# A convolution over phases and a mixer in three stages, in a fused gMLP and Conformer encoder layer

## What was changed

The mixer becomes three stages over all 16 tiles: first z_b and the GLU of all four groups; then z_v, z_u, the spatial gating, the convolution and its layer norm, interleaved; then stage_F for all tiles, and after it the SwiGLU part, whose units are as before. The normed input of all 2,048 tokens stays on the chip in the second half of the residual tile, so 8 of the 16 tiles of x are read a second time ahead of stage_F.

In the convolution a token is 16 q + r with phase r. The scratch tensor holds [channel, phase, q], and one load brings 8 channels x 16 phases to the 128 partitions. A block of 8 channels is then three products (lags of q), each with 128 values of q by 128 channel-and-phase columns: the data are the stationary side and a weight of 128x128, mostly zeros, is the moving side. There are 64 such blocks, in 16 banks of four; each bank begins with a product of 3 rows that adds the bias. VectorE expands the weights (build_cw, 8 calls of 8 instructions). The output has q on the partitions, so stage_E1 is gone; ScalarE copies each bank to cbuf, reading by channel and writing 32 channels of each phase 2,048 bytes apart. The GLU product reads its inputs by phase (a stride of 16 elements) and writes runs of q.

The core of the diff:

```diff
+QH = NQ + 2
+LAGS = 3
...
-    h_v = h_d.rearrange("(b c) t -> c b t", c=32)
+    h_v = h_d.rearrange("(b c) r q -> (c r) b q", c=8)
...
+        ZB_BANKS = [(2, 3), (4, 5)]
+        ZV_BANKS = [2, 3]
...
+            def store_h(k):
+                sp.wait_ge(s["v_gluh"], 1)
+                sp.wait_ge(s["v_glu"], glu_of(NG - 1, k) + 1)
+                sp.dma_start(out=h_d[128 * k:128 * k + 128, :, :], in_=stag[:, k, :, :]).then_inc(s[f"d_st{k}"], 16)
+
+            def load_h(k):
+                sp.wait_ge(s[f"d_st{k}"], 16)
+                sp.dma_start(out=hT[:, 16 * k:16 * k + 16, :], in_=h_v[:, 16 * k:16 * k + 16, :]).then_inc(s[f"d_hs{k}"], 16)
...
+            sp.dma_start(out=grow[:], in_=rows_d[:, D:2 * D]).then_inc(s["d_g2"], 16)
+            sp.wait_ge(s["p_zu"], 4 * NG)
+            for t in range(8, NT):
+                sp.dma_start(out=xres[:, t, :], in_=x_v[:, t, :]).then_inc(s[f"d_xr{(t - 8) // 4}"], 16)
+            for t in range(NT):
                 transpose_tile(1 + NT + t)
...
-            def conv(g, k):
-
-                b = k % 2
+            def conv(u):
+
+                b = CV_BANKS[u % 2]
                 wait_bank(b)
-                pe.wait_ge(s["v_cw"], 1)
-                pe.wait_ge(s[f"d_hs{k // 2}"], 64 * (g + 1))
-                for q in range(QUADS):
-                    for j in range(4):
-                        ins = pe.matmul(bank(b)[32 * j:32 * j + 32, :], lhsT=cw[:, (4 * k + j) * QUADS + q, :],
-                                        rhs=hs[:, 4 * k + j, 28 - 4 * q:28 - 4 * q + 512],
-                                        start=(q == 0), stop=(q == QUADS - 1), tile_position=(0, 32 * j))
+                pe.wait_ge(s["v_cw"], u // 2 + 1)
+                pe.wait_ge(s[f"d_hs{u // 4}"], 16)
+                pe.matmul(bank(b), lhsT=onesb[0:3, :], rhs=brow[0:3, 32 * u:32 * u + 32].unsqueeze(2).broadcast_to([3, 32, NR]),
+                          start=True, stop=False)
+                for i in range(4):
+                    for lag in range(LAGS):
+                        ins = pe.matmul(bank(b)[:, 128 * i:128 * i + 128], lhsT=hT[:, 4 * u + i, 2 - lag:2 - lag + NQ],
+                                        rhs=cw[(u // 2) % 2][:, ((u % 2) * 4 + i) * LAGS + lag, :, :],
+                                        start=False, stop=(i == 3 and lag == LAGS - 1))
                 ins.then_inc(s["p_cv"], 1)
-                held[b] = (s["a_cT"], 4 * g + k + 1)
...
-                        conv(g, k)
-                    stage_E1(g)
-                    z_b(i, 1)
-                    z_b(i, 2)
-                    stage_E2(g)
...
+            for g in range(1, NG):
+                for j in range(4):
+                    pe.wait_ge(*dma_T(tile_of(4 * g + j)))
+                for k in range(4):
+                    z_b(g, k)
...
+            for j in range(4):
+                z_v(2, j)
+                conv(12 + j)
+            z_u(2, 0)
+            z_u(2, 1)
+            spatial(2, 0)
+            spatial(2, 1)
+            z_u(2, 2)
+            spatial(2, 2)
+            stage_E2(0)
+            z_u(2, 3)
+            spatial(2, 3)
+
+            z_v(3, 0)
+            z_v(3, 1)
+            stage_E2(1)
+            z_v(3, 2)
+            z_v(3, 3)
+            z_u(3, 0)
+            z_u(3, 1)
+            spatial(3, 0)
+            spatial(3, 1)
+            stage_E2(2)
+            z_u(3, 2)
+            spatial(3, 2)
...
+            stage_F(0, 0)
+            stage_F(1, 0)
+            stage_E2(3)
+            stage_F(0, 1)
+            stage_F(1, 1)
+            for t in range(2, NT):
+                stage_F(t)
+
+            for ui in range(NU):
                 for c in range(PORTIONS[UNITS[ui][0]]):
                     gate_up(ui, c)
-                    if c < 4 and ui < NU - 1:
+                    if ui >= 1 and c < 4 and ui < NU - 1:
...
-            def evacuate_conv(g, k):
-                act.wait_ge(s["p_cv"], 4 * g + k + 1)
-                act.activation(out=cT[g % 2][:, k, :], in_=bank(k % 2), func=AF.Identity,
-                               bias=cpk[:, C_CB + k:C_CB + k + 1], scale=1.0).then_inc(s["a_cT"], 1)
+            def evacuate_conv(u):
+                act.wait_ge(s["p_cv"], u + 1)
+                if u == 0:
+                    for k in range(4):
+                        act.wait_ge(s[f"d_st{k}"], 16)
+                    act.wait_ge(s["v_bias"], 1)
+                act.copy(out=cbuf[:, :, 32 * u:32 * u + 32].rearrange("p r c -> p c r"),
+                         in_=bank(CV_BANKS[u % 2]).rearrange("p (c r) -> p c r", r=NR)).then_inc(
+                    s["a_cT"], 1)
...
             def silu_conv(g, k):
                 lo = 512 * (k % 2)
                 act.wait_ge(s["p_E2"], 4 * g + 2 * (k // 2) + 2)
-                if g >= 1:
-                    act.wait_ge(s["p_F"], 4 * g)
-                act.activation(out=yTb[:, k, :], in_=bank16(E2_BANKS[k])[:, lo:lo + 512], func=AF.Silu,
+                act.activation(out=yTb[:, k, :].rearrange("p (q r) -> p r q", r=NR)[:, 4 * g:4 * g + 4, :],
+                               in_=bank16(E2_BANKS[k])[:, lo:lo + 512].rearrange("p (j q) -> p j q", j=4), func=AF.Silu,
                                scale=cpk[:, C_LG + k:C_LG + k + 1], bias=cpk[:, C_LB + k:C_LB + k + 1]).then_inc(s["a_si"], 1)
...
-            def glu(m, b):
+            def glu(g, k):
+                m = glu_of(g, k)
                 dve.wait_ge(s["a_th"], m + 1)
                 dve.wait_ge(s["p_zb"], 2 * m + 2)
-                if m >= 4:
-                    _, done, value = staging(m)
-                    dve.wait_ge(done, value - 16)
-                dve.scalar_tensor_tensor(out=staging(m)[0], in0=sig[m % 2], scalar=1.0, in1=bank(b), op0=ALU.add,
+                dve.scalar_tensor_tensor(out=stag[:, k, :, 2 + 32 * g:34 + 32 * g],
+                                         in0=sig[m % 2].rearrange("p (q r) -> p r q", r=NR), scalar=1.0,
+                                         in1=bank(ZB_BANKS[m % 2][1]).rearrange("p (q r) -> p r q", r=NR), op0=ALU.add,
                                          op1=ALU.mult).then_inc(s["v_glu"], 1)
...
+            def build_cw(i):
+
+                if i == 0:
+                    dve.wait_ge(s["d_we"], 16)
+                    for n in range(NT - 3, NT + 1):
+                        dve.wait_ge(*dma_T(n))
+                if i >= 2:
+                    dve.wait_ge(s["p_cv"], 2 * i - 2)
+                for c in range(8):
+                    ins = dve.tensor_scalar(out=cw[i % 2][:, :, c, :], in0=wexp[:, 24 * i:24 * i + 24, :],
+                                            scalar1=cpk[:, C_C8 + c:C_C8 + c + 1], scalar2=0.5, op0=ALU.mult, op1=ALU.mult)
+                ins.then_inc(s["v_cw"], 1)
...
             def c_stats(t):
-                b = E1_BANKS[t % 4]
-                dve.wait_ge(s["p_E1"], t + 1)
-                step(dve.bn_stats(out=bnc[t % 2], in_=bank(b)))
+                dve.wait_ge(s["a_cT"], 16)
+                step(dve.bn_stats(out=bnc[t % 2], in_=cbuf[:, t, :]))
                 after_small()
                 dve.bn_aggr(out=mvc[:, 2 * t:2 * t + 2], in_=bnc[t % 2]).then_inc(s["v_cst"], 1)
 
```

More of the change, by code:

```diff
@@ L126, in build_program @@
[L126 to L130, removed]
-        wsT = sb([128, 4, 128], BF16)
[L132 to L136, removed]
+        o_x = region(65536)
+        xres = place(o_x, [128, NT, D], F32)
@@ new lines, in build_program @@
+        xsT = place(o_x + 32768, [128, 8, TOK], BF16)
+        o_ya = region(16384)
+        yaT = place(o_ya, [128, 4, TOK], BF16)
+        xring = [place(o_ya + 4096 * i, [128, D], F32) for i in range(4)]
+        o_wb = region(16384)
+        wb_f = place(o_wb, [128, 4 * 2048], BF16)
+        wb = place(o_wb, [128, 4, 8, 256], BF16)
+        wout = place(o_wb, [128, 8, D], BF16)
+        o_wv = region(16384)
+        wv_f = place(o_wv, [128, 4096], BF16)
+        wv = place(o_wv, [128, 8, 512], BF16)
@@ L137, in build_program @@
+        grow = place(o_cw + 4096, [128, D], F32)
+        wexp = sb([128, 64 * LAGS, NR], BF16)
+        cn = [sb([128, 512], BF16) for _ in range(4)]
+        wsT = sb([128, 4, 128], BF16)
+        brow = sb([128, 512], BF16)
         o_v = region(8192)
@@ L159, in build_program @@
[L159 to L164, removed]
+        tmp = sb([128, 512], F32)
+        uT = [sb([128, 512], F32) for _ in range(2)]
+        cpk = sb([128, C_END], F32)
+        identb = sb([128, 128], BF16)
+        onesb = sb([128, 128], BF16)
+        biasT = sb([128, 4, 128], F32)
@@ L325, in sync_program @@
+            for t in range(NT):
                 transpose_tile(1 + NT + t)
[L326 removed]
+            for n in range(2 * NT - 3, 2 * NT + 1):
                 sp.wait_ge(*dma_T(n))
@@ L434, in pool_program @@
+            gp.wait_ge(s["p_zb"], 32)
+            gp.dma_start(out=wout, in_=wout_d.rearrange("c p n -> p c n")).then_inc(s["d_wout"], 16)
+            for t in range(12):
+                v_rsqrt(t)
```

(184 more changed lines are left out.)

739 lines of the change are left out of this document (283 added, 456 removed), and 7 rows, old and new, of the table SEMS.

## What the kernel has to compute

```python
xn = rms_norm(h, norm1_g)
z = jnp.einsum('bsd,de->bse', xn, w_in)
z_a, z_b = z[..., :2 * A_WIDTH], z[..., 2 * A_WIDTH:]

u, v = jnp.split(jax.nn.gelu(z_a), 2, axis=-1)
v = layer_norm(v, ln_g, ln_b)                    # then by blocks of 128 positions, 4 heads
sg = jnp.einsum('hij,bnjhc->bnihc', w, vb) + b_s.T[None, None, :, :, None]
y_a = u * sg.reshape(bsz, s, A_WIDTH)

a, g = jnp.split(z_b, 2, axis=-1)
c = a * jax.nn.sigmoid(g)
c = depthwise_causal_conv(c, conv_w) + conv_b    # 31 taps, each channel by itself
y_b = jax.nn.silu(layer_norm(c, ln_g, ln_b))

h = h + jnp.einsum('bse,ed->bsd', jnp.concatenate([y_a, y_b], -1), w_out)
h = h + swiglu(rms_norm(h, norm2_g), w_gate, w_up, w_down)
y = rms_norm(h, final_norm_g)
```

## Where the time went without the edit

| what | value |
|---|---|
| time of the kernel, median of 2 runs | 711.24 us (710.77 to 711.7) |
| time of the profiled execution | 710.55 us |
| its span on the slowest core (5) | 709.0 us |
| spans of the 8 cores | 704.1 to 709.0 us |
| granted TensorE clock by core | 0.994 to 0.999 |
| TensorE matmul (PE) busy | 683.6 us, 96% |
| VectorE (DVE) busy | 308.6 us, 44% |
| ScalarE (ACT) busy | 184.7 us, 26% |
| GpSimd (POOL) busy | 92.3 us, 13% |
| chain that ended last: PE, DMA | 82%, 12% |
| matmuls of gate_up (L592) | 1408, 316.5 us busy |
| matmuls of down (L605 and L620) | 704, 163.9 us busy |

### Its profile

One profiled execution on the slowest core, in us unless ns is written; L12 is line 12 of the kernel. 1 busy time (PEld: TensorE's weight loads), 2 busy tenths in 40 slices (PEclk: granted clock), 3 DMA queues, 4 the chain that ended last, 5 costly groups with the idle time before them and its releaser, 6 DMA issues.

```text
span 709.0 us, 11082 instructions; the slowest of 8 cores (704.1 to 709.0 us)
## 1 busy us (share of the span) xinstructions
PE 683.6 (96%) x3696; PEld 316.1 (45%) x3696; DVE 308.6 (44%) x372; ACT 184.7 (26%) x303; POOL 92.3 (13%) x214
## 2 busy tenths in 40 slices
PE   4997999999999999999999999999999999999996
PEld 1443544544544544444444444444444444444442
DVE  2567256356464254433323333233333333356535
ACT  3442463463353341111111111111111111132313
POOL 2222233233302310100100000100010000011101
PEclk9999999999999999999999999999999999999999
DMA  8999973197169654392540000730007300022212
GB/s 191 173 220 216 177 144 58 35 211 119 39 120 157 109 78 87 77 158 49 80 96 3 1 1 0 115 64 1 0 4 116 60 0 1 1 90 89 104 76 118
DMA packets 52184, 61.00 MB, mean 86 GB/s; under 512 B 32002, under 2 KB 42370, under 8 KB 51108
## 3 DMA queue, kind: packets, MB, share of 16 engines
q1 hardware_dynamic: 46340, 36.45, 21.8%
q0 software_dynamic: 5648, 23.60, 20.8%
q10 hardware_dynamic: 144, 0.26, 0.1%
HBM read 66.03 MB, written 10.52 MB: 108 GB/s over the span
## 4 chain that ended last, share of the span: by engine, by line
PE 82%; DMA 12%; issue 2%; ACT 1%; SPq 1%; DVE 1%; POOL 1%; DVEq 0%; ACTq 0%; POOLq 0%
PE psall L592 43%; PE psall L605 19%; PE psall L472 5%; PE psall L530 4%; PE psall L574 4%; DMA arena<-arena 3%; DMA arena<-x 2%; PE psall L517 2%; PE psall L620 2%; DMA arena<-w_in 2%; DMA arena<-w_up 2%; DMA h_scratch<-arena 1%; PE psall L545 1%; DMA arena<-bsb 1%; PE psall L496 1%
## 5 line engine op out<-in xcount | busy, mean ns | idle before, releaser
L592 PE MATMUL psall<-arena 128*128 128x512 bf16 x1408 | 316.5, 379 | 1.0 <-DMA arena<-w_up 0.8
L592 PEld LDWEIGHTS psall<-arena 128*128 128x128 bf16 x1408 | 137.5, 98 | 167.3 <-issue 2.1
L605 PE MATMUL psall<-arena 128*128 128x512 bf16 x640 | 149.9, 379 | 0.0
L987 DVE TENSOR_TENSOR arena<-arena,psall 128x512 bf16<-128x512 f32 x88 | 60.5, 688 | 192.4 <-PE psall L592 184.3
L813 ACT ACTIVATE arena<-psall 128x512 f32<-128x512 f32 x88 | 52.3, 595 | 315.7 <-PE psall L592 315.7
L993 DVE TENSOR_TENSOR arena<-arena,psall 128x1024 f32<-128x1024 f32 x72 | 87.9, 1221 | 83.2 <-PE psall L605 83.2
L605 PEld LDWEIGHTS psall<-arena 128*128 128x128 bf16 x640 | 62.6, 98 | 75.5
L730 ACT ACTIVATE arena<-arena 128x1024 bf16<-128x1024 f32 (+2 forms) x50 | 52.0, 1041 | 104.4 <-DVE arena L979 43.6
L472 PE MATMUL psall<-arena 128*128 128x512 bf16 x256 | 58.1, 383 | 0.0
L344 POOL TENSOR_SCALAR arena<-arena 128x1 f32<-128x1 f32 (+1 forms) x80 | 21.4, 267 | 277.8 <-ACT arena L730 207.8
L574 PE MATMUL psall<-arena 128*128 128x512 bf16 x256 | 55.9, 379 | 0.0
(11 more groups left out here) (73 smaller groups left out, 315.2 us busy)
## 6 DMA issues: line engine op xcount, KB each, us to landing
arena<-h_scratch SPq DMA_DIRECT2D x32, 270.0 KB, 7.2
arena<-x SPq DMA_DIRECT2D x16, 512.0 KB, 10.8
y<-arena SPq DMA_DIRECT2D x15, 512.0 KB, 2.6
arena<-w_gate POOLq DMA_DIRECT2D x9, 512.0 KB, 9.6
arena<-w_up POOLq DMA_DIRECT2D x9, 512.0 KB, 12.3
arena<-w_in POOLq DMA_DIRECT2D x3, 1024.0 KB, 18.1
arena<-w_down POOLq DMA_DIRECT2D x3, 1024.0 KB, 8.9
arena<-w_down POOLq DMA_DIRECT2D x2, 1280.0 KB, 19.1
```

Source lines behind the costliest of these rows:

```text
L592: ins = pe.matmul(bank(bk), lhsT=wt[:, 1024 * c + 128 * dc:1024 * c + 128 * dc + 128], rhs=hnT[g][:, dc, :], start=(dc == 0), stop=(dc == 7))
L605: ins = pe.matmul(bank(bk + hf), lhsT=actT[ui % 2][:, c, 128 * j:128 * j + 128], rhs=wdb[p % 2][:, 1024 * c + 512 * hf:1024 * c + 512 * hf ...
L987: dve.tensor_tensor(out=actT[ui % 2][:, c, :], in0=sl[m % 2], in1=bank(PU_BANKS[m % 2]), op=ALU.mult).then_inc(s["v_act"], 1)
```

## Timing with the edit

The edit cost 12.8% of the run time.

The changed kernel takes 802.69 us (median of 11 runs) against 710.64 us before (10 runs): a ratio of 1.128, 95% interval 1.126 to 1.130. In some executions of every kernel the cores of one die or of both show a lower clock and the time is longer; all ratios and differences here leave these out, and without them the changed kernel took 801.53 us (7 of the 11 runs), 91 us more than before.

A forecast was written before the change was run, and what follows sets the result against it. TensorE was taken to bound the kernel where the change acts, with the DMA engines full in both early stretches. From 711 us, 14 us of TensorE work less and 8 us of waits more gave 705 us, range 692 to 720.

The forecast's parts named there:

- The time given back in waits: Mixer: TensorE waits in the first stage, second stage and ahead of the output projection, 8 us in the sum.
- The work removed from TensorE: Mixer: 36.2 us out; 14 to 22 us of products and 3.5 us of bias products in; net 11 to 18, say 14.
- The first stage, priced by volume: Last group needs x and 2 MB of weights, some 51 us; TensorE there at about 62 us; idle stays or grows 3 us.
- VectorE's weight expansions as the second stage's limit: Second stage: 64 expansions of about 0.41 us, 26 us, make VectorE about as full as TensorE; some 3 us of waits.
- the case for the other side: Expansions, strided GLU reads and evacuations at half rate: 30 us of waits, 727 us; slower by over 2% had chance 0.15.
- The wait ahead of the output projection: Last layer norm, turn and SiLU covered by two half tiles only; some 2 us more of waits.

## Review

### Why the prediction was wrong

The forecast was 705 us, from 692 to 720, with a chance of 0.15 for slower by over 2%. Measured were 801.5 us (802.7 over all runs), 91 us above the kernel before and over 80 us above the range's upper end. The work saved was forecast well, 14 us against 16.6 us. The time given back in waits was forecast as 8 us and was 86 us of idle time of TensorE, with 22 us of slower products on top; this is the term that failed.

**The main cause.** TensorE, 96% busy before, has stretches without work in the new mixer: its idle time went from 25.4 to 111.1 us, and 73.7 us of it stand in two places. First, the SiLU of the convolution writes bf16 values with a stride of 16 elements, to bring the tokens from phase order back to their own order. It took 2579 ns in place of 787 ns, 16 times, and late in the second stage and at the start of the third TensorE waited 42.5 us for ScalarE. With that write alone made contiguous the instruction took 775 ns, these waits 22.2 us and the kernel 775.75 us: 26 us of the 91. Second, the first stage uses up a token group of z_b in about 14 us at the full rate (64 products of 218 ns), while the transposes of the next group's input are issued late and share the DMA engines with weight loads: TensorE waited 31.2 us for them, against 4.3 us before. Holding the weight loads back alone gave 783.32 us (18.2 us less) and cut the last transpose from 14.07 to 3.07 us; scaling the four tiles ahead of the GLU work alone gave 788.28 us (13.3 less); with the contiguous write in place both together gave 20 us. Third, the layer norm can begin only when all channels of all tokens are convolved, so its chain of statistics, GpSimd, normalization and turn has little other work of TensorE beside it: leaving the statistics out on top of the three edits (write, order and loads) gave 10 us more, 745.14 us. These three causes are 56 of the 91 us. A fourth lies on the same chain: with the three edits, and with gelu in place of the SiLU so that ScalarE changes no table there, the kernel took 750.3 and 750.9 us in place of 755.6, about 5 us less.

**Point by point.**

- The work removed from TensorE, the old convolution and the float32 turns for 192 products and 16 bias products: forecast 36.2 us out and 18 to 26 us in, 14 us net. Measured 19.6 us in, 16.6 us net. This step held.
- The first stage, priced by volume: 51 us of DMA for what the last group needs, TensorE there at 62 us, so 3 us of waits more. This step failed. What it needed was not the volume in all but one chain, the scaling and the transpose of each group's fourth tile; the transpose took 11 and 14 us with weight loads beside it, and 5 and 3 us with the loads held. The DMA engines were at 0.98 and 0.92 in those two waits and at 0.47 and 0.40 in the working stretches ahead of them, so a sum of bytes over the whole stage could not show it. The count had the transposes' number and no time for one of them.
- VectorE's weight expansions as the second stage's limit, 3 us or, at worst, most of 30 us. This step failed. They took 314 ns each and not 410 (the price was taken from an instruction with a float32 input, and theirs is bf16), and with 48 of the 64 left out, on top of the three edits, the kernel took 753.7 against 755.6 us, on one run.
- The strided operands. The sum had no term for them, and the case for the other side named the GLU reads and the evacuations at half the rate. Those took 1018 against 686 ns and 1050 against 689 ns. The one that counted, the SiLU's strided write at 3.3 times its old duration, was in neither. No run undid the GLU's reads or the evacuation's write, so their share of the 91 us is not known; TensorE waited 2.4 us for a GLU product in the changed kernel, 6.2 us with the three edits, and not at all before.
- The wait ahead of the output projection: forecast 2 us more, measured 10.3 + 8.9 us, and still 4.1 + 3.1 us with the contiguous write; 16.5 us of waits for the turns ahead of it, left with the three edits, were in no term. The mechanism (two half tiles as the only cover) was right, its size was not.
- The clock. The sum took idle time as its own length. In the stretches where TensorE was half idle its granted clock was 0.59 to 0.84, and TensorE's work took 22 us more than at the old rates. That it is all the clock's is argued from where it stands and not from a run, but by this estimate a microsecond of wait cost about 1.3 us.

On the strided writes the Trainium skill, SBUF — State Buffer, section "Door 1: The DMA port swizzle", states that SBUF has lines of 16 bytes and that each access that crosses to a new line pays. The bf16 write with a stride of 32 bytes agrees in direction: (2579 - 775) / 512 = 3.5 ns more for each element. But the float32 write with a stride of 2,048 bytes also takes a new line each time, and it cost 1050 ns against 586 ns for a contiguous copy, 0.9 ns for each element. So the line rule alone does not give the size.

**What stays open.** With the write, the order and the loads mended and without the statistics the kernel still took 745.14 us, 36 us above the kernel before. In the profiles 35.3 us of it are idle time (60.7 against 25.4 us), in more than ten places of 1 to 7 us each, and of the saved work of 16.6 us only 1.4 us are left (682.2 us busy against 683.6). Two suspects were tried, both with the statistics in: without the table changes between gelu and SiLU about 5 us went, without most of the weight expansions at most about 2 us. The strided reads of the GLU and the strided evacuation of the convolution were not tried. That the rest comes from the three-stage order as such, in which each stage has fewer independent chains to fill waits with, is argued from this spread of small waits and was not shown.

### What to carry to other kernels

Ahead of a change that takes work off the engine that is busy all the time, list for each new stage what covers each of its chains: the last link of a group's input (here a transpose of 3 to 14 us behind the scaling of the fourth tile) has to be issued at least its own time ahead of the moment at which the engine wants the group. Look at what else the DMA engines carry in that very stretch, and not at the mean over a stage. The new layout did not remove the permutation, it moved it; find the instruction that now carries it and price its strided side, narrow writes first. And price idle time of TensorE with the slower work around it, not alone.

### What the runs showed of the hardware

- ScalarE, bf16 from PSUM to SBUF, 128x512: 775 ns to contiguous runs, 2579 ns with a stride of 16 elements. A float32 copy to addresses 2,048 bytes apart: 1050 ns, against 586 ns for a contiguous one.
- ScalarE, a change of table between gelu and SiLU: 1.28 us for the load, 1.42 us in all.
- VectorE, 128x512 float32 product with both inputs read at a stride of 16 elements: 1018 ns against 686 ns. A bf16 expansion of 384 elements: 314 ns.
- TensorE, products of 128 columns with a 128x128 stationary side: 13.5 us for 192, 70 ns each.
- A DMA transpose of a 128x1024 bf16 tile: 3.07 us alone, 14.07 us beside weight loads (those of z_u and of the convolution) that another queue had started 1 to 2 us earlier.
